# The masked dt*A array of the segment sums on ScalarE instead of VectorE, and the order of two products of x

**Trace summary.** One profiled execution on the slowest core, in us unless ns is written; L12 is line 12 of the kernel. 1 busy time (PEld: TensorE's weight loads), 2 busy tenths in 40 slices (PEclk: granted clock), 3 DMA queues, 4 the chain that ended last, 5 costly groups with the idle time before them and its releaser, 6 DMA issues.

```text
span 1808.2 us, 31999 instructions; the slowest of 8 cores (1802.8 to 1808.2 us)
## 1 busy us (share of the span) xinstructions
PE 1583.6 (88%) x11048; PEld 962.3 (53%) x11048; DVE 968.7 (54%) x1502; ACT 594.9 (33%) x937; POOL 494.4 (27%) x523
## 2 busy tenths in 40 slices
PE   4766995899999899989998999989999999887991
PEld 2443652467546664566446654566456654564470
DVE  2557362274575747485647556574747554663211
ACT  2433321232433342334334343334233333333101
POOL 1221070000740145012801172014601190017205
PEclk9878998899999999999999999999999999998996
DMA  9999869712555245623663255524561356224531
GB/s 189 193 127 158 151 171 141 200 66 82 186 159 154 68 152 175 181 66 128 186 191 101 83 180 159 154 68 152 174 182 65 117 178 188 72 74 133 158 105 47
DMA packets 68374, 249.41 MB, mean 138 GB/s; under 512 B 8310, under 2 KB 8566, under 8 KB 67484
## 3 DMA queue, kind: packets, MB, share of 16 engines
q1 hardware_dynamic: 54368, 193.71, 34.0%
q0 software_dynamic: 13552, 53.11, 17.0%
q10 hardware_dynamic: 300, 0.55, 0.1%
HBM read 257.49 MB, written 39.87 MB: 164 GB/s over the span
## 4 chain that ended last, share of the span: by engine, by line
PE 77%; DVE 9%; issue 6%; DMA 4%; ACT 2%; POOL 2%; DVEq 0%; ACTq 0%; POOLq 0%; SPq 0%
PE bank L839 33%; PE bank L868 13%; PE bank L668 9%; PE bank L809 7%; PE bank L655 3%; DMA sb_slot<-wscr 3%; PE bank L818 2%; DVE sb_gn L1260 1%; DMA sb_hT<-x 1%; DVE sb_l_st L1083 1%; DVE sb_F L1224 1%; PE bank L724 1%; PE bank L728 1%; DVE sb_F L1148 1%; PE bank L634 1%
## 5 line engine op out<-in xcount | busy, mean ns | idle before, releaser
L839 PE MATMUL bank<-sb_hT,sb_slot 128*128 128x512 bf16 x2816 | 620.0, 383 | 28.9 <-DMA sb_slot<-wscr 26.6
L839 PEld LDWEIGHTS bank<-sb_hT,sb_slot 128*128 128x128 bf16 x2816 | 276.9, 99 | 366.3 <-issue 42.5
L868 PE MATMUL bank<-sb_slot,sb_act 128*128 128x256 bf16 x2816 | 332.7, 276 | 4.1 <-DVE sb_act L1311 3.7
L868 PEld LDWEIGHTS bank<-sb_slot,sb_act 128*128 128x128 bf16 x2816 | 275.2, 99 | 48.6 <-issue 10.4
L1311 DVE TENSOR_TENSOR sb_act<-sb_sgf,bank 128x512 bf16<-128x512 f32 x176 | 118.7, 684 | 304.7 <-PE bank L839 293.9
L1049 ACT ACTIVATE sb_sgf<-bank 128x512 f32<-128x512 f32 x176 | 105.1, 597 | 437.2 <-PE bank L839 389.3
L1148 DVE SCALAR_TENSOR_TENSOR sb_F<-sb_pre,sb_cf,sb_F 128x512 f32<-128x512 bf16 x192 | 236.5, 1233 | 19.0 <-ACT sb_F L956 5.6
L668 PE MATMUL bank<-sb_xT,sb_slot 128*128 128x512 bf16 x768 | 176.9, 385 | 10.9 <-ACT sb_act L935 10.9
L491 POOL TENSOR_TENSOR sb_hb<-sb_hb,sb_cf 128x1024 f32<-128x1024 f32 x64 | 160.9, 2514 | 8.6 <-ACT sb_hb L1060 8.0
L493 POOL TENSOR_TENSOR sb_hb<-sb_hb,sb_cf 128x1024 f32<-128x1024 f32 x64 | 157.8, 2466 | 9.2
L559 POOL TENSOR_SCALAR sb_rms<-sb_rss 128x2 f32<-128x2 f32 x33 | 6.3, 191 | 511.2 <-ACT sb_gn L1021 511.2
(11 more groups left out here) (210 smaller groups left out, 1781.4 us busy)
## 6 DMA issues: line engine op xcount, KB each, us to landing
sb_slot<-wscr SPq DMA_DIRECT2D x297, 512.0 KB, 4.4
sb_hb<-x SPq DMA_DIRECT2D x32, 512.0 KB, 10.0
y<-sb_hb POOLq DMA_DIRECT2D x32, 512.0 KB, 4.2
wscr<-wp POOLq DMA_DIRECT2D x30, 512.0 KB, 61.4
sb_slot<-wscr SPq DMA_DIRECT2D x32, 384.0 KB, 5.5
sb_hT<-x POOLq DMA_DIRECT2D x32, 256.0 KB, 9.3
sb_slot<-wp POOLq DMA_DIRECT2D x9, 512.0 KB, 21.8
wscr<-sb_slot SPq DMA_DIRECT2D x9, 512.0 KB, 9.9
```

The costliest lines, as they stand in the source:

```text
L839: m = e.matmul(pt, sl[:, kc, cols(jj)], hT[:, kc, :], start=kc == 0, stop=kc == 7)
L868: m = e.matmul(pt[:, 0:256], act_b[:, f, cols(b)], w_, start=f == 0, stop=f == 21)
```

**Starting point.**

- time, median of 3 runs: 1808.98 us (1807.03 to 1811.41)
- profiled execution: 1809.5 us, span of its slowest core 1808.2 us
- TensorE busy: 1583.6 us (88%)
- VectorE busy: 968.7 us (54%)
- ScalarE busy: 594.9 us (33%)
- GpSimd busy: 494.4 us (27%)
- chain that ended last: PE 77%, DVE 9%, issue 6%, DMA 4%, ACT 2%, POOL 2%
- L1186, VectorE, the product of "L", 128x1024 f32: x33, 40.2 us, mean 1219 ns
- L1203, VectorE, x times the skip weight: x33, 22.4 us, mean 679 ns
- L1208, VectorE, xdt times the decay to the end: x33, 22.5 us, mean 680 ns
- granted TensorE clock, slowest core: 0.955 of full speed

**Reference program.**

```python
xdt = xs * dt[..., None]
cum = jnp.cumsum(dt * a, axis=time_in_block)
seg = cum[l] - cum[s]                        # for every head, l and s in the block
decay = jnp.exp(jnp.where(causal, seg, -jnp.inf))
cb = einsum('bclgn,bcsgn->bclsg', cm, bm)
y_diag = einsum('bclsgr,bcsgrp->bclgrp', cb[..., None] * decay, xdt)
to_end = jnp.exp(cum[:, :, -1:] - cum)
block_states = einsum('bclgn,bclgrp->bcgrpn', bm, xdt * to_end[..., None])
s = block_decay * s + block_states           # carried from block to block
y_off = einsum('bclgn,bcgrpn->bclgrp', cm, s_prev) * jnp.exp(cum)[..., None]
y = y_diag + y_off + d_skip[:, None] * xs
```

**Modification.** The one VectorE product of "L" becomes eight ScalarE activations, one a head, with the function Identity and the head's column of dt*A as the scale. TensorE's "seg" waits for all eight. On VectorE, in "fa", the product that weights x for the state (xdte) goes ahead of the skip product (xsD), which is now the last that reads the bank.

```diff
@@ TensorE
                 elif st == "seg":
-                    e.wait_ge(dve_L, no("L", t, i))
+                    e.wait_ge(act_L, 8 * no("L", t, i))
@@ ScalarE
+                elif st == "L":
+                    e.wait_ge(dve_dtA, no("dta", max(t, 1)))
+                    if gb:
+                        e.wait_ge(pe_seg, gb)
+                    for h in range(8):
+                        e.activation(out=L[:, h, :].bitcast(F32R), in_=tri_f, func=AF.Identity,
+                                     scale=dtA[:, ix(t, i), h:h + 1]).then_inc(act_L, 1)
@@ VectorE
-                elif st == "L":
-                    e.wait_ge(dve_dtA, no("dta", max(t, 1)))
-                    if gb:
-                        e.wait_ge(pe_seg, gb)
-                    e.tensor_tensor(out=L.bitcast(F32R), in0=tri_f.unsqueeze(1).broadcast_to([128, 8, 128]),
-                                    in1=dtA[:, ix(t, i), :].unsqueeze(2).broadcast_to([128, 8, 128]),
-                                    op=ALU.mult).then_inc(dve_L, 1)
                 elif st == "fa":
...
-                    e.tensor_tensor(out=h3(xsD[par]), in0=h3(px),
-                                    in1=cfc(DSK, 8).unsqueeze(2).broadcast_to([128, 8, 64]), op=ALU.mult).then_inc(EV[("fa", t, i)][0], 1)
                     e.wait_ge(dve_xdt, gb + 1)
                     if gb > 1:
                         e.wait_ge(pe_st, gb - 1)
                     e.tensor_tensor(out=h3(xdte[par]), in0=h3(xdt[par][:]),
                                     in1=e_of(t, 2, i).unsqueeze(2).broadcast_to([128, 8, 64]),
                                     op=ALU.mult).then_inc(dve_xdte, 1)
+                    e.tensor_tensor(out=h3(xsD[par]), in0=h3(px),
+                                    in1=cfc(DSK, 8).unsqueeze(2).broadcast_to([128, 8, 64]), op=ALU.mult).then_inc(EV[("fa", t, i)][0], 1)
```

More of the change, by code:

```diff
@@ L234, in build @@
             "pe_dn", "pe_ini", "pe_gus", "pe_hts"))
[L235 to L238, removed]
+        act_ab, act_tap, act_silu, act_dt, act_edt, act_sb, act_sq, act_n1, act_n2, act_kvo, act_L = map(sem, (
+            "act_ab", "act_tap", "act_silu", "act_dt", "act_edt", "act_sb", "act_sq", "act_n1", "act_n2", "act_kvo", "act_L"))
+        dve_init, dve_kvh, dve_hal, dve_halo, dve_cv, dve_dt, dve_dtA, dve_cum, dve_xdt, dve_xdte, dve_MT = map(
+            sem, ("dve_init", "dve_kvh", "dve_hal", "dve_halo", "dve_cv", "dve_dt", "dve_dtA", "dve_cum",
                   "dve_xdt", "dve_xdte", "dve_MT"))
```

**Estimate beforehand.** TensorE was taken to set the mixer's pace; waits of 1.0 + 0.6 + 0.8 = 2.4 us a tile, less 0.5 to 1.0, gave 11 to 15 us over eight tiles, 8 likeliest: 1817 us, range 1806 to 1827.

**Effect.** Change in run time: +1.1%.

The changed kernel took 1832.5 us (median of six runs) against 1812.0 us for the kernel before beside it: a ratio of 1.0112, with a 95% interval of 1.0091 to 1.0132, so some 20 us slower. The forecast was 1817 us with a range to 1827 us: the direction was right, the size too small by more than half.

What follows compares the result with a forecast made beforehand.

Steps and rivals of the forecast that it cites:

- What bounds the mixer stage: Mixer stage: TensorE sets the pace with short waits; little of the about 40 us taken off VectorE is on the chain.
- what VectorE gives back: Second block: VectorE is early for the bank reads, some 0.5 to 1.0 us a tile taken off the sum.
- The array on ScalarE at 3.2 us, from starts 0.40 us apart: Each block: eight ScalarE activations, starts 0.40 us apart as in the nearest rows, take 3.2 us, against 1.22 before.
- "Seg" of the first block 1.0 us late: A tile's first block: ScalarE free at about 954.9, array done at 958.1, so "seg" starts 1.0 us late.
- State product of the second block 0.6 us late: Second block: "st" waits for the bank's last reader, now the skip product after one more product, 0.6 us later.
- 0.4 us in the third and fourth block: Array precedes the first exponent; second "sc" starts 1.1 us late, wait before "oa" absorbs about 0.7, leaving 0.4 each.
- The step that failed: The sum over the mixer: 2.4 us a tile, less some 0.5 to 1.0; over eight tiles 11 to 15 us.
- The 8 us that I took as likeliest: Whole kernel: 8 us likeliest, below 11 to 15, since a scale without a bias column may come cheaper than 0.40.
- The rival, a gain because the array hides: Activations 0.25 us apart or less, array 2 us, hidden in exponents' slack; ends about 1803 us; chance of faster 0.14.

Runs made afterwards that it cites:

- the pair of filled kernels: Changed kernel and kernel before, each with unused matmuls ahead of "st" in each tile's second block and of its last "mt": 8.0 us apart in the stretch.

**Why the prediction was wrong: right in its direction, too small in its size.**

**The main cause.** The kernel became slower mainly because the skip product, the last reader of the bank that TensorE's state product claims next in each tile's second block, now runs last. TensorE's wait there grew from 11.4 to 17.7 us over the kernel's 8 tiles. Behind the longer idle stretch the granted clock fell to its lower level for 3.4 us in nearly every tile, and the same 22 down matmuls took 4.17 us where they take 2.56; together these made the way from the second to the third "seg" (the product that forms a block's segment sums, one a block) 2.5 us longer, 20.50 us instead of 17.97 in the tile that was read. Between tile 2 and tile 8, six mixers, a core took 1210.5 us instead of 1196.1. The exchange of the two products alone, with the array left on VectorE, took 1205.4, and the array on ScalarE alone, with the old order, 1199.7.

```profile
PE bank L783 <- DVE sb_xT L1209: 17.7, 8, 2.3
...
PE bank L724 <- ACT sb_xT L987: 6.0, 16, 0.8
```

That is from the changed kernel's list of TensorE's waits (line waited for, total us, times, longest us). In the kernel before, the first of them read, and the wait before the output projection, which is gone from the list after:

```profile
PE bank L783 <- DVE sb_xT L1203: 11.4, 8, 1.5
...
PE bank L809 <- DVE sb_sgf L1228: 8.5, 16, 0.5
```

**What bounds the mixer stage: right.** TensorE sets the pace there with short waits, and taking 36 us off VectorE's busy time bought almost nothing: the distance from the first to the second "seg" of a tile went from 9.50 to 9.39 us. I had taken 0.5 to 1.0 us a tile off the sum for what VectorE gives back; it was 0.1.

**The array on ScalarE at 3.2 us, from starts 0.40 us apart: too long.** Eight activations took 2.44 us. The row that I took the distance from has a column as scale and another as bias; the new ones have only a scale. Each lasts 0.39 us, and they start (2.44 - 0.39) / 7 = 0.29 us apart. The Trainium skill, "ScalarE: Activation LUTs", section "What ACT_TABLE_LOAD costs", gives 186 ns + 0.833 ns an element, 93 ns for each pointer operand, and an overlap of 93 ns between neighbours; an estimate by that page is 386 ns and 293 ns apart, and the trace agrees with 391 ns and 0.29 us. This step, mis-sized by a third, made two of my terms too large.

**"Seg" of the first block 1.0 us late: mis-sized.** "Seg" starts 4.04 us after the start of the down products ahead of it (969.16 to 973.20) where it started 3.53 us after (953.62 to 957.15): 0.5 us, because the array is done sooner than I had it.

**State product of the second block 0.6 us late: right mechanism, a little small.** It waits 0.8 us longer (6.3 us in 8 tiles). Besides the 0.6 us of one more product, the product for the state now follows directly on the one whose result it reads, and starts 0.85 us after it where the skip product started 0.60 us after.

**0.4 us in the third and fourth block: wrong.** The second score product does wait for the late exponent (6.0 us in 16 times), but the wait before the output projection, 8.5 us in 16 times, takes nearly all of it up: from the third to the fourth "seg" it is 16.58 us in the tile that was read, before and after, and 16.66 and 16.75 us in the mean of that core's seven tiles. The reading that a later wait absorbs an earlier one was right; its size, 0.7 us, was above the wait of 0.54 us that the row showed, and with the shorter array the absorption is nearly complete.

**The step that failed: the sum had waits only.** I forecast 2.4 us of waits a tile, less 0.5 to 1.0, and the waits cost 6.6 us in six tiles, 1.1 a tile (1.3 by the pair of filled kernels), so that sum was too large. The 8 us that I took as likeliest, below that sum because the array might be cheaper, are 1.0 a tile and close to the waits. That is in part luck: no sum stood behind them, and the terms were wrong in both directions (too much for the first, third and fourth block, too little for the second, too much taken off). What was missing is the clock: the sum had nothing for a fall of TensorE's granted clock behind a longer wait, and gave no reason for leaving it out. Between tile 2 and tile 8 the kernel before had 2 to 4 falls a core and the changed kernel 6 to 9, 1.7 us each: 7.8 of the 14.4 us. With unused matmuls in the two longest of a tile's waits the falls went to none on seven cores of eight, and the changed kernel took 1199 us in that stretch; the kernel before, filled in the same way, went from 1196.1 to 1190.8. So the falls follow TensorE's idle stretches, and the change's waits alone are worth 7 to 8 us there. With only the wait before the state product filled, the falls behind it went from 45 of 48 second blocks to none, more came at the tile's end, and 1206.4 us were left.

**What the time adds to that.** Some 6 of the 20 us lie outside the stretch. The metric is the slowest core. Before, the cores of a profile ended within 5.4 us of each other; after, within 16.9 us, partly because they had 6 to 9 falls. The rest comes from the start: the first mixer of tile 2 began at 353.9 to 359.2 us before and at 355.2 to 366.9 after. Some 2 us of that is the first tile's longer mixer, on all cores; why cores 0, 3 and 4, which began it at 363.7 to 366.9 us, were 5 to 12 us behind the others there, with falls and with waits for weight loads of 26 to 31 us where the kernel before has 25.0 to 27.4 on the cores that were read, stays open.

**The rival, a gain because the array hides: half of it happened.** I had named as the strongest way to the other side that the activations follow each other at 0.25 us or less and the array hides. They followed at 0.29 us, and the array mostly hides. It would still not have been a gain: the array alone, with the old order of the products, was 3.6 us slower in the stretch, and its ratio was 1.0072 (1.0022 to 1.0122).

**What to carry to other kernels.**

When work is moved within an engine, ask which instruction is the last reader of a buffer that the bounding engine claims next, and keep that reader early; an exchange of two equal products cost here more than moving 36 us of work to another engine. Where TensorE bounds, count its idle stretches and not only their sum: look at the granted clock in windows behind each wait, since a wait that was 0.9 us longer cost 2.5 us here. Take the distance of small instructions from a row with the same kinds of operands.

**What was not expected of the hardware.**

- The clock's falls could be counted so exactly that the rest of the stretch agreed within 0.6 us on all eight cores of the kernel before: 3.4 us at the lower level cost 1.7 us.
- Filling one idle stretch removed the falls behind it and more came behind the next one, 50 us on, and filling both removed them (7.8, then 4.8, then 0.1 falls a core). Matmuls whose products nobody used made the stretch 11.4 us shorter.
- A granted clock of 0.81 held for 100 to 165 us in sum on some cores of two chips, all of it in the first 500 us. In all five profiles it came to neighbouring cores in pairs (6 and 7; 0 and 1; 0 and 1; 2 to 5; all but 4 and 5). With the array alone cores 6 and 7 had it and ended at 1823.4 and 1830.2 us; 4 and 5 of the same die didn't, and ended at 1810.6 and 1805.4. The Trainium skill, "TensorE: Matmul & The Clock Gate", section "Seeing it yourself", describes a limiter that takes a whole die to 13/16 of the clock, 0.81; the level agrees, the whole die doesn't.
